# Group B attention spread over two projections, its neighbours' evictions moved to VectorE, and modulation blocks dealt out anew

**Trace summary.** The page is one execution under the profiler, slowest core; times in us unless marked ns, Lnnn a source line. Parts: engine busy times, 40 slices in busy tenths (PEclk is TensorE's granted clock), DMA queues, the critical chain, the costliest instruction groups (busy, mean ns, idle before and its releaser), DMA issues.

```text
span 3152.2 us, 41098 instructions; the slowest of 8 cores (3139.2 to 3152.2 us)
## 1 busy us (share of the span) xinstructions
PE 2904.6 (92%) x15468; PEld 1389.0 (44%) x15468; DVE 1269.2 (40%) x1920; ACT 1008.5 (32%) x1739; POOL 289.7 (9%) x317
## 2 busy tenths in 40 slices
PE   3859888889999999999998998889999999999997
PEld 2325445444444444444444444444444444444443
DVE  2126711455540443442444355345540343443445
ACT  3036777344322220220225155244322220220223
POOL 0013500000100001001000000000000001001001
PEclk9879999999999999999999999989999999999998
DMA  9989545694949749858757995394947737747659
GB/s 200 154 125 152 87 76 81 98 184 147 111 60 116 90 57 108 84 67 117 91 70 171 159 156 91 77 168 135 128 53 93 93 52 90 81 60 93 72 70 121
DMA packets 362712, 333.71 MB, mean 106 GB/s; under 512 B 43478, under 2 KB 343302, under 8 KB 354582
## 3 DMA queue, kind: packets, MB, share of 16 engines
q0 software_dynamic: 331536, 263.48, 65.0%
q1 hardware_dynamic: 30982, 67.60, 6.9%
HBM read 533.68 MB, written 44.07 MB: 183 GB/s over the span
## 4 chain that ended last, share of the span: by engine, by line
PE 80%; DMA 7%; ACT 4%; DVE 3%; issue 3%; POOL 1%; SPq 1%; another core or an unknown queue 1%; DVEq 0%; ACTq 0%; POOLq 0%
PE PS L1221 38%; PE PS L1235 17%; PE PS L1195 7%; PE PS L1048 7%; PE PS L1045 4%; DMA M<-w_mod 3%; ACT M L1420 1%; PE PS L957 1%; DMA M<-xs 1%; PE PS L1157 1%; DMA M<-w_in 1%; DMA M<-xp 1%; PE PS L1175 1%; SPq L2022 1%; DMA M<-w_up 1%
## 5 line engine op out<-in xcount | busy, mean ns | idle before, releaser
L1221 PE MATMUL PS<-M 128*128 128x512 bf16 x5632 | 1221.8, 380 | 10.6 <-ACT M L1447 5.8
L1221 PEld LDWEIGHTS PS<-M 128*128 128x128 bf16 x5632 | 551.5, 98 | 678.8 <-issue 18.6
L1235 PE MATMUL PS<-M 128*128 128x512 bf16 x2816 | 613.6, 380 | 0.0
L1823 DVE SCALAR_TENSOR_TENSOR M<-PS,taps,M 128x1023 f32<-128x1023 f32 (+1 forms) x176 | 225.4, 1281 | 771.3 <-ACT M L1458 771.3
L1458 ACT ACTIVATE M<-PS,taps 128x1024 f32<-128x1024 f32 x176 | 211.7, 1204 | 938.5 <-PE PS L1221 938.5
L1235 PEld LDWEIGHTS PS<-M 128*128 128x128 bf16 x2816 | 275.7, 98 | 332.9 <-issue 5.7
L1048 PE MATMUL PS<-M 128*128 128x512 bf16 x1536 | 360.3, 384 | 10.1 <-DMA M<-w_in 9.3
L1826 DVE SCALAR_TENSOR_TENSOR M<-PS,taps,M 128x1023 f32<-128x1023 f32 (+1 forms) x176 | 225.5, 1281 | 18.4
L1195 PE MATMUL PS<-M 128*128 128x512 bf16 x1024 | 226.8, 383 | 1.6 <-ACT M L1409 0.8
L1048 PEld LDWEIGHTS PS<-M 128*128 128x128 bf16 x1536 | 147.5, 99 | 170.1 <-issue 21.7
L1843 DVE TENSOR_TENSOR M<-PS,M 128x512 f32<-128x512 f32 x192 | 126.8, 686 | 234.2 <-PE PS L1235 234.2
(11 more groups left out here) (185 smaller groups left out, 2069.7 us busy)
## 6 DMA issues: line engine op xcount, KB each, us to landing
M<-w_up POOLq DMA_DIRECT2D x80, 1024.0 KB, 18.3
M<-w_mod POOLq DMA_DIRECT2D x24, 2048.0 KB, 28.9
M<-w_down POOLq DMA_DIRECT2D x32, 1408.0 KB, 13.1
M<-w_in POOLq DMA_DIRECT2D x18, 2048.0 KB, 22.6
M<-xs SPq DMA_DIRECT2D x16, 1024.0 KB, 13.9
M<-w_out POOLq DMA_DIRECT2D x8, 2048.0 KB, 24.3
M<-xp SPq DMA_DIRECT2D x16, 1024.0 KB, 9.7
ys<-M SPq DMA_DIRECT2D x8, 1024.0 KB, 5.7
```

The source lines that it names most:

```text
L1221: m = e.matmul(out=bank(pb + tb), lhsT=W[:, c, hf * 256 + ci * 128:hf * 256 + (ci + 1) * 128], rhs=hT[:, c, tb * 512:(tb + 1) * 512], star ...
L1235: m = e.matmul(out=bank(b), lhsT=gT[:, k, t * 128:(t + 1) * 128], rhs=W[:, k, :], start=k == 0, stop=k == 10)
L1823: e.scalar_tensor_tensor(out=a3[:, :, 1:ln], in0=p3[:, :, 0:ln - 1], scalar=taps[:, 0, ch:ch + 1], in1=a3[:, :, 1:ln], op0=ALU.mult, op1=A ...
```

**Old kernel.**

| what | value |
|---|---|
| three timed runs | 3218.84, 3444.23, 3180.76 us; median 3218.84 us |
| profiled execution | 3153.77 us |
| span of its slowest core | 3152.2 us (3139.2 to 3152.2) |
| busy: TensorE, VectorE, ScalarE, GpSimd | 92%, 40%, 32%, 9% |
| mean granted TensorE clock by core | 0.972 to 0.977 |
| chain that ended last | TensorE 80%, DMA 7%, ScalarE 4%, VectorE 3%, issue 3% |

**Reference program.**

```python
# adaLN: six vectors per token group
m = silu(cond) @ w_mod + b_mod          # shift1, scale1, gate1, shift2, scale2, gate2
h = rms_norm(x, g_attn_pre) * (1 + sc1) + sh1
qa, ka, va, qb, kb, vb = split(h @ w_in)            # 4608 columns, heads of 128
# group A, 8 heads: latent tokens attend to an 8 x 16 window of the grid, with a bias, and to the cached context
oa = neighbourhood_attention(qa, ka, va, cache_a_k, cache_a_v, rpb)
# group B, 8 query heads on 2 key heads: RMS-normalised q and k, rotary positions
kb_all, vb_all = concat(cache_b_k, rope(kb)), concat(cache_b_v, vb)
ob = attend(rope(qb), kb_all, vb_all)               # full softmax, 1280 keys
x = x + ga1 * rms_norm(concat(oa, ob) @ w_out, g_attn_post)
h = rms_norm(x, g_ffn_pre) * (1 + sc2) + sh2
x = x + ga2 * rms_norm(conv_ffn(h, w_up, conv_w, conv_b, w_down), g_ffn_post)
```

**Patch.**

`MODS` names the modulation blocks that stand beside each projection of the latent tokens; the order in which weights are loaded follows it. The totals given to `Side` for group B come down, to the sum of what its steps yield, so that the steps reach to the end of vA1. The evictions of kA1 and vA1 of the latent tokens, and those of group B's turned outputs, go from ScalarE to VectorE.

```diff
-MODS = {..., "kvB": ((2, 0), (2, 1), (2, 2)), "qB0": ((2, 3),), "qB1": ((3, 0),),
-        "kA1": ((3, 1), (3, 2)), "vA1": ((3, 3), (4, 0), (4, 1)), "qA1": ((4, 2), (4, 3))}
+MODS = {..., "kvB": ((2, 0), (2, 1), (2, 2)), "qB0": ((2, 3), (3, 0)), "qB1": ((3, 1), (3, 2)),
+        "kA1": ((3, 3), (4, 0)), "vA1": ((4, 1), (4, 2), (4, 3)), "qA1": ()}
...
-             ("kA1", s0), (3, 0), ("vA1", s2), (3, 1), (3, 2), ("qA1", s0), (3, 3), (4, 0), (4, 1), (4, 2), (4, 3)]
+             (3, 0), (3, 1), ("kA1", s0), (3, 2), (3, 3), ("vA1", s2), (4, 0), (4, 1), ("qA1", s0), (4, 2), (4, 3)]
...
-            sB = Side(attn_B(g, (0, 1), ((2, 3), (4, 5))), 106.0)
+            sB = Side(attn_B(g, (0, 1), ((2, 3), (4, 5))), 74.0)
         else:
-            sB = Side(attn_B(g, (0, 1), ((4, 5), (2, 3))), 28.0)
+            sB = Side(attn_B(g, (0, 1), ((4, 5), (2, 3))), 21.2)
...
# ScalarE: turned_out for keys goes, v_out returns early for vA1, b_T goes
-                e.copy(out=kA[:, i // 2, 256 + (i % 2) * 512:256 + (i % 2 + 1) * 512], in_=bank(b)).then_inc(*by("in_out", key))
...
+                if nm == "vA1":
+                    return
...
-                e.copy(out=OT[:, 8 + h, s * 512:(s + 1) * 512], in_=bankb(ob)[:, 0:512]).then_inc(*by("ot_B", (g, un)))
...
# VectorE: the same three
+                if nm[0] == "k":
+                    e.tensor_copy(out=kA[:, hh, 256 + tb * 512:256 + (tb + 1) * 512], in_=bank(b)).then_inc(*by("q_out", key))
...
+            def v_out(key, b):
+                g, nm, t = key
+                if nm == "vA1":
+                    q.wait_ge(*to("in_full", key))
+                    e.tensor_copy(out=vA[:, 2 + t, :, :], in_=bank(b).rearrange("p (h d) -> p h d", h=4)).then_inc(*by("q_out", key))
...
             def b_T(g, h, s, ob, un):
+                n = 512 if g else 256
                 q.wait_ge(*to("b_t", (g, un)))
+                if g == 0:
+                    q.wait_ge(*to("yo%d" % (2 + h // 4), (1, 2 + h // 4, 0)))
+                e.tensor_copy(out=OT[:, 8 + h, s * n:(s + 1) * n], in_=bankb(ob)[:, 0:n]).then_inc(*by("ot_B", (g, un)))
```

More of the change, by code:

```diff
@@ L240 @@
 M5 = {(0, 0): 0, (1, 0): 1, (2, 0): 2, (2, 2): 3}
-MODS = {"qA0": (), "kA0": (), "vA0": (), "kvB": ((2, 0), (2, 1), (2, 2)), "qB0": ((2, 3),), "qB1": ((3, 0),),
-        "kA1": ((3, 1), (3, 2)), "vA1": ((3, 3), (4, 0), (4, 1)), "qA1": ((4, 2), (4, 3))}
+MODS = {"qA0": (), "kA0": (), "vA0": (), "kvB": ((2, 0), (2, 1), (2, 2)), "qB0": ((2, 3), (3, 0)), "qB1": ((3, 1), (3, 2)),
+        "kA1": ((3, 3), (4, 0)), "vA1": ((4, 1), (4, 2), (4, 3)), "qA1": ()}
 B_STEPS = {0: [(h, s, 0) for h in range(8) for s in range(4)], 1: [(h, qb, c) for h in range(8) for qb in range(2) for c in range(10)]}
@@ L408, in dense_in @@
             ic = icnt[0]
-            out = "q_out" if turned and nm[0] == "q" else "in_out"
+            out = "q_out" if turned or (g, nm) == (1, "vA1") else "in_out"
             u = p.bank((b,), ((out, key),))
@@ L1069, in a_ready @@
                     q.wait_ge(*to("q_out", (1, "qA1", 2 * h + s // 4)))
-                    q.wait_ge(*to("in_out", (1, "kA1", 7)))
+                    q.wait_ge(*to("q_out", (1, "kA1", 7)))
                     q.wait_ge(*to("ca_out", 1))
@@ L1132, in a_o @@
                 else:
-                    q.wait_ge(*to("in_out", (1, "vA%d" % half, 7)))
+                    q.wait_ge(*to("q_out" if half else "in_out", (1, "vA%d" % half, 7)))
                     q.wait_ge(*to("cv", (half, 1)))
@@ L1482, in scalar_engine @@
             do = {"setup3": setup3, "n1": n1, "raw": raw, "q1_out": q1_out, "k1_out": k1_out, "modulate": modulate, "fix": fix, "ca": ca, "cb": cb,
-                  "turned_out": turned_out, "v_out": v_out, "tok_out": tok_out, "norm_out": norm_out, "norm_root": norm_root, "heads_T": heads_T,
-                  "a_p": a_p, "a_t": a_t, "a_o": a_o, "b_s": b_s, "b_T": b_T, "o_out": o_out, "o_chain": o_chain, "put_mod": put_mod,
+                  "v_out": v_out, "tok_out": tok_out, "norm_out": norm_out, "norm_root": norm_root, "heads_T": heads_T,
+                  "a_p": a_p, "a_t": a_t, "a_o": a_o, "b_s": b_s, "o_out": o_out, "o_chain": o_chain, "put_mod": put_mod,
                   "conv": conv, "f_out": f_out, "fin_rs": fin_rs}
@@ L1654, in turned_out @@
                 hh, tb = i // 2, i % 2
-                if nm[0] != "q":
-                    return
                 q.wait_ge(*to("in_full", key))
-                if g == 1:
+                if nm[0] == "k":
+                    e.tensor_copy(out=kA[:, hh, 256 + tb * 512:256 + (tb + 1) * 512], in_=bank(b)).then_inc(*by("q_out", key))
+                elif g == 1:
                     e.tensor_scalar(out=qA[:, hh, tb * 512:(tb + 1) * 512].rearrange("p (r q) -> p r q", q=64),
@@ L1781, in b_T @@
             def b_T(g, h, s, ob, un):
-                if g:
-                    return
+                n = 512 if g else 256
                 q.wait_ge(*to("b_t", (g, un)))
-                q.wait_ge(*to("yo%d" % (2 + h // 4), (1, 2 + h // 4, 0)))
-                e.tensor_copy(out=OT[:, 8 + h, s * 256:(s + 1) * 256], in_=bankb(ob)[:, 0:256]).then_inc(*by("ot_B", (g, un)))
+                if g == 0:
+                    q.wait_ge(*to("yo%d" % (2 + h // 4), (1, 2 + h // 4, 0)))
+                e.tensor_copy(out=OT[:, 8 + h, s * n:(s + 1) * n], in_=bankb(ob)[:, 0:n]).then_inc(*by("ot_B", (g, un)))
             def o_out(g, t, j, b, st):
@@ L1862, in vector_engine @@
                   "k1_out": k1_out, "shift_T": shift_T, "modulate": modulate, "fix_part": fix_part, "fix": fix, "taps": taps_T, "cb": cb,
-                  "bias_mask": bias_mask, "mod_block": mod_block, "mod_cols": mod_cols, "turned_out": turned_out, "tok_out": tok_out,
+                  "bias_mask": bias_mask, "mod_block": mod_block, "mod_cols": mod_cols, "turned_out": turned_out, "v_out": v_out, "tok_out": tok_out,
                   "norm_out": norm_out, "norm_sum": norm_sum, "norm_scale": norm_scale, "rope_sum": rope_sum, "heads_T": heads_T, "a_s": a_s,
```

**After the run.** Slower: a run takes 0.62% more time than it did.

| what | before | after |
|---|---|---|
| median of 21 timed runs | 3172.28 us | 3186.91 us |
| lowest of 21 | 3152.76 us | 3166.54 us |
| ratio, after to before | | 1.0062, 95% interval 1.0037 to 1.0088 |
| profiled execution: span of the slowest core | 3152.2 us | 3173.0 us |

The change made the kernel slower by 0.6%, some 20 us. (The ratio leaves out runs in which one die was held at a lower clock; the medians do not.)

What follows compares the result with a forecast made beforehand. ScalarE's exponentials were taken to set the pace while group B runs. Some 20 us saved in latent kA1 and vA1, 2 in the context tokens, 5 charged for blocks: net about 17 less, 3170 us, range 3120 to 3215.

Steps and rivals of the forecast that it cites:

- The context tokens' group B is short; I give it 2 us: Context tokens' projections beside group B attention: the change was to gain 2 us there, the stage being short.
- The latent tokens' kA1 and vA1 save some 20 us by an even spread of group B's exponentials: Latent kA1 and vA1: five exponentials behind each of 32 half tiles, 150 to 160 us plus about 5 of modulation blocks.
- 4.7 to 5.0 us: Latent kA1 and vA1: estimated time of each half tile after the change, with five exponentials behind it.
- The base, 183.2 us: Latent kA1 and vA1 before the change: time in the chain of waits, from 395.36 to 578.53 us.
- Earlier blocks cost 5 us beside qB0 and qB1: Latent qB0 and qB1: each now wants two modulation blocks, whose loads share a queue with projection weights; 5 us charged.
- The blocks that leave qA1 cancel: Latent qA1: the two modulation blocks that leave it arrive elsewhere, so no net gain or loss.
- The strongest way to the other side was late modulation blocks: Moved blocks all late, four waits of some 15 us, spread gains nothing: 3240 us; slower by over 2% given 0.05.

**Why the prediction was wrong.**

The main cause of the outcome is a part of the change to which the prediction gave one clause. The context tokens' group B attention is cut into units, whose steps are dealt out between the half tiles (8 matmuls each) of two projections: TensorE makes a unit's score product, later its output product, VectorE normalises that, and TensorE then turns (transposes) the result. Lowering the total that the dealing is given, from 28.0 to 21.2, set these steps into a fixed order in which TensorE asks for each unit's turning right after its output product, 0.2 us later, while VectorE still normalises it. TensorE waits for this 31 times instead of 15, 37.8 us instead of 18.8, and the stretch grew from 96.1 to 117.6 us. With that number alone put into the kernel before, the kernel took 1.0073 of its time; with that number alone put back in the changed kernel, 0.9993.

- **"The context tokens' group B is short; I give it 2 us" of gain.** This is the step that failed: +21.5 us instead of -2. The term was taken from the small amount of work; the waits that the prediction names end at 950 us, and this stretch begins near 1945 us. The trace of before held the answer: 15 waits of TensorE for VectorE's normalisation, up to 1.9 us each, which depend on where among the half tiles a step falls. The total was read as a measure of how evenly the work is spread; it is also the phase at which the steps meet the half tiles. A total that puts exactly one unit behind every half tile freezes that phase, for good or ill. With the steps moved one place and the same total, the stretch took 80.0 us and the kernel 0.9945 of the time before.
- **The latent tokens' kA1 and vA1 save some 20 us by an even spread of group B's exponentials.** The pace was right, the saving was not: 177.8 to 168.6 us in the median of the cores, 9.2 us. Half tiles of kA1 begin 4.9 us apart (the second at 420.00, the seventh at 444.39 us on the slowest core), and 4.7 to 5.0 us had been estimated. Left out of the sum were its ends: the first half tile took 8.0 us to the start of the second (411.96 to 420.00 us), the last of kA1 8.0 us (489.36 to 497.32 us), and the last of vA1 10.4 us to qA1 (573.35 to 583.79 us). The base, 183.2 us, was also taken from the slowest core, where the wait for modulation weights at the end of vA1 was longest (7.0 us, against 3.9 to 6.3 us on the others); counted from the first score product, as in the median's 177.8 us, it is 180.3 us there. With the modulation blocks put back the stretch took 171.3 us, so 2.7 us of the 9.2 go with the blocks; how the rest divides between the spread and the evictions moved to VectorE is not shown.
- **Earlier blocks cost 5 us beside qB0 and qB1.** About right: +6.6 us, of which the run with the blocks put back gives 5.8 us to them. On the slowest core it is one wait of 6.5 us, for a load that took 28.5 us and was issued 1.7 us behind a projection's weights on the same queue, as the prediction had it.
- **The blocks that leave qA1 cancel.** Nearly: qA1's stretch fell by 1.9 us.
- **The strongest way to the other side was late modulation blocks.** The kernel did turn out slower, but by another way; putting the blocks back changed nothing that the intervals can tell (1.0069 against 1.0062).

So the 2 us of gain forecast for the context tokens came out as 21.5 us of loss, and of the 15 us that the latent tokens were to gain, their three stretches brought 4.5 us. The changed kernel with the context tokens' total put back bears this out: it took 0.9993 of the time before, interval 0.9959 to 1.0026, where 15 us less would be 0.9953. That the measured 3186.91 us lies within the stated 3120 to 3215 us is owed to the width of that range and not to the working, which had the change come out faster.

Two statements of the Trainium skill bear on this. The Trainium skill, in "TensorE: Matmul & The Clock Gate", section "Architectural detail: the array is 16× 32×32, not 1× 128×128", calls VectorE's queue strictly first in, first out, and says that TensorE's can pull weight loads ahead of matmuls. The trace agrees on VectorE: the reciprocal of a unit began at 1981.22 us, behind a cast ahead of which VectorE had stood idle for 2.16 us, until ScalarE's copy; and on TensorE no matmul of the next half tile passed the waiting turning. In "Perfetto Trace Analysis", section "Optimization Strategy", the Trainium skill says that a gap which repeats can mean too few buffers. Here it did not: the waits went from 37.8 to 3.7 us with the same buffers, by one place in the order of issue.

**What to carry to other kernels.**

Where one engine's list is woven from two streams, an even spread has a phase: write out the steps that fall between two blocks of the main stream, and see that a step which needs another engine's answer stands a whole block behind the step that asks. A ratio that does not divide wanders through the phases, and only some of the steps wait (15 turnings here, a stretch of 96.1 us); one that puts a whole unit into every round gets the same phase each time, here 117.6 or 80.0 us by one place in the order. A change that retunes the same knob in two places is two changes, and the one in the cheaper-looking place needs its own look at the waits.

**What was not expected of the hardware.**

The way from an output product through VectorE's normalisation to the turning (the transpose of its result) costs TensorE 0.73 to 0.96 us of standing still, with 0.17 and 0.42 us of VectorE's own work in it, and 1.51 to 1.65 us when one cast of 0.43 us, itself waiting for another engine, stands ahead in VectorE's order (1.93 us once, at the end of the list). A half tile of 1.73 us between the two hides all of it: with the steps moved one place, 3 waits are left of 31, and those three are at the end of the list, where no half tile stands between.
